# Expert layers of a two-layer backbone: two tables laid side by side, one gather of 8 KB rows a slot

## The diff under test

The two tables are laid out as one of 8 KB rows, u and v of an expert side by side, by a reshaping of the inputs ahead of the launch. One gather a slot brings both halves into a ring of eight double rows, and the lag between u and v is gone: dot, weight, diagonal and weighted sum of a slot follow one another. ScalarE makes each weight by itself (Gelu on one column, a copy scaled by the gate, the diagonal). The queries are issued in 16 slices of 8 matmuls, and the searches and the post-norm are placed at other steps. The double rows take more memory, so the candidates share the scores' buffer and the residual is loaded into z.

```diff
-RING = 12
-DIAGS = 16
-LAG = 32
-AHEAD = 8
-BATCH = 16
-STEPS_BEFORE = 6
+RING = 8
+DIAGS = 8
...
+QUERY_AT = [19 + 8 * j // 3 for j in range(16)]
+SCORE_AT = [QUERY_AT[4 * g + 3] + 3 for g in range(4)]
+SEARCH_AT = {SCORE_AT[n // 4] + 2 + 2 * (n % 4): n for n in range(16)}
+SEARCH_AT.update({72 + 5 * n // 2: 16 + n for n in range(ROUTE_STEPS - 16)})
+EXPS_AT = 72 + 5 * 9 // 2 + 1
...
-        ring, diag = sb("ring", [P, RING, D]), sb("diag", [P, DIAGS, P])
+        ring, diag = sb("ring", [P, RING, 2 * D]), sb("diag", [P, DIAGS, P])
...
-                for at, (which, n) in enumerate(order):
-                    if which == "u" and n % SLOTS == 0 and n:
+                for n in range(N):
+                    if n % SLOTS == 0 and n:
                         pool.wait_ge(slot_ready, n // SLOTS)
-                    if at >= RING:
-                        old, m = order[at - RING]
-                        if old == "u":
-                            pool.wait_ge(dots_done, m + 1)
-                        elif by_vector(m):
-                            pool.wait_ge(dve_used, m // SHARE + 1)
+                    if n >= RING:
+                        old = n - RING
+                        if by_vector(old):
+                            pool.wait_ge(dve_used, old // SHARE + 1)
                         else:
-                            pool.wait_ge(pe_used, earlier(m) + 1)
+                            pool.wait_ge(pe_used, earlier(old) + 1)
                     k = n % SLOTS
-                    gather_row(pool, t["peer_u"] if which == "u" else t["peer_v"], ring[:, at % RING, :],
-                               slot[n // SLOTS % 3][:, k:k + 1]).then_inc(row_in[at % RING], 16)
+                    gather_row(pool, t["peer_uv"], ring[:, n % RING, :], slot[n // SLOTS % 3][:, k:k + 1]).then_inc(row_in[n % RING], 16)
...
-                        mm = pe.matmul(ps[:, y_bank(p) + c, :], diag[:, d % DIAGS, :], ring[:, v_at[n] % RING, c * 512:(c + 1) * 512],
+                        mm = pe.matmul(ps[:, y_bank(p) + c, :], diag[:, d % DIAGS, :], ring[:, n % RING, D + c * 512:D + (c + 1) * 512],
                                        start=(k == 0), stop=(k == SLOTS - 2))
...
-                def gelu(p, j):
-
-                    cols = slice(j * BATCH, (j + 1) * BATCH)
-                    act.wait_ge(dots_done, SLOTS * p + (j + 1) * BATCH)
-                    act.activation(wts[p % 2][:, cols], raw[p % 2][:, cols], ACT.Gelu).then_inc(gelu_done, 1)
...
+                def weight(n):
+
+                    p, k = n // SLOTS, n % SLOTS
+                    col = slice(k, k + 1)
+                    act.wait_ge(dots_done, n + 1)
+                    act.activation(wts[p % 2][:, col], raw[p % 2][:, col], ACT.Gelu).then_inc(gelu_done, 1)
+                    act.wait_ge(gelu_done, n + 1)
+                    act.activation(wts[p % 2][:, col], wts[p % 2][:, col], ACT.Copy, scale=gates[p % 2][:, col]).then_inc(w_ready, 1)
                     if by_vector(n):
                         return
-                    p, k, d = n // SLOTS, n % SLOTS, earlier(n)
-                    act.wait_ge(w_ready, n // BATCH + 1)
+                    d = earlier(n)
+                    act.wait_ge(w_ready, n + 1)
                     if d >= DIAGS:
                         act.wait_ge(pe_used, d - DIAGS + 1)
-                    act.activation(diag[:, d % DIAGS, :], consts["ident"][:], ACT.Copy, scale=wts[p % 2][:, k:k + 1]).then_inc(diag_ready, 1)
+                    act.activation(diag[:, d % DIAGS, :], consts["ident"][:], ACT.Copy, scale=wts[p % 2][:, col]).then_inc(diag_ready, 1)
...
-                for step in range(N + LAG):
+                for step in range(N):
                     p, k = step // SLOTS, step % SLOTS
-                    if p < NT:
-                        dot(step)
-                    if k % BATCH == 2 and 0 < step < N + BATCH and step > BATCH:
-                        weights((step - 2) // BATCH - 1)
+                    dot(step)
+                    if p and 2 <= k < 6:
+                        post(p - 1, k - 2)
+                    if p and 7 <= k < 10:
+                        post(p - 1, k - 3)
...
-                    if step >= LAG and by_vector(step - LAG):
-                        weigh(step - LAG)
-                post_first(NT - 1)
-                post_last(NT - 1)
+                    if step and by_vector(step - 1):
+                        weigh(step - 1)
+                weigh(N - 1)
+                for part in range(7):
+                    post(NT - 1, part)
...
-    r["peer_u"] = a["peer_u"].reshape(DEPTH * EXPERTS, D)
-    r["peer_v"] = a["peer_v"].reshape(DEPTH * EXPERTS, D)
+    r["peer_uv"] = np.stack([a["peer_u"], a["peer_v"]], axis=2).reshape(DEPTH * EXPERTS, 2 * D)
```

More of the change, by code:

```diff
@@ L2038, in route_buffers @@
          "top": sb("top", [P, NS, TOPK]), "topi": sb("topi", [P, NS, TOPK], U32), "topf": sb("topf", [P, NS, TOPK]),
-         "cand": sb("cand", [P, PH, TOPK, TOPK]), "best": sb("best", [P, PH, TOPK]), "pos": sb("pos", [P, PH, TOPK], U32),
+         "best": sb("best", [P, PH, TOPK]), "pos": sb("pos", [P, PH, TOPK], U32),
          "half": sb("half", [P, PH, TOPK], U32), "posf": sb("posf", [P, 2, PH, TOPK]), "i0": sb("i0", [P, PH, TOPK]), "i1": sb("i1", [P, PH, TOPK]),
          "ex": sb("ex", [P, PH, TOPK]), "r8": sb("r8", [P, 2, PH])}
+    b["cand"] = b["sc"][:].rearrange("p a b -> p (a b)").rearrange("p (h k n) -> p h k n", h=PH, k=TOPK)
     return b
@@ L2055, in route_turn, with route_query @@
         tr.then_inc(q["tr_done"], 1)
-def route_queries(pe, r, p, g):
+def route_query(pe, r, p, hp):
     b, q, ps, n, banks = r["b"], r["q"], r["ps"], p - r["first"], r["q_banks"]
-    if g == 0:
+    g, x = hp // 4, hp % 4
+    if hp == 0:
         pe.wait_ge(q["tbT_ready"], 2 * n + 2)
@@ L2064, in route_queries @@
             pe.wait_ge(r["wq_in"], 16)
-    if 4 * n + g >= len(banks):
+    if x == 0 and 4 * n + g >= len(banks):
         pe.wait_ge(q["q_ready"], 4 * n + g - len(banks) + 1)
+    for k in range(KT):
+        mm = pe.matmul(ps[:, banks[g % len(banks)], x * P:(x + 1) * P], r["wq"][:, k, hp * P:(hp + 1) * P], b["tbT"][:, k, :], start=(k == 0), stop=(k == KT - 1))
+    if x == 3:
+        mm.then_inc(q["q_done"], 1)
+def route_queries(pe, r, p, g):
     for x in range(4):
[L2068 to L2071, removed]
+        route_query(pe, r, p, 4 * g + x)
 def route_scores(pe, r, p, g):
@@ L2214, in peer_stage @@
     N = NT * SLOTS
-    order, u_at, v_at = row_order(N)
     kind = lambda p: tiles[p] < CTX_TILES
@@ L2221, in peer_stage @@
         g, bb = sb("g", [P, D]), sb("b", [P, D])
-        ring, diag = sb("ring", [P, RING, D]), sb("diag", [P, DIAGS, P])
+        ring, diag = sb("ring", [P, RING, 2 * D]), sb("diag", [P, DIAGS, P])
         tb, mod, gate, slot, gates = b["tb"], b["mod"], sb("gate", [P, D]), b["slot"], b["gates"]
-        z, hres, y = sb("z", [P, D]), sb("hres", [P, D]), sb("y", [P, D])
+        z, y = sb("z", [P, D]), sb("y", [P, D])
         raw, wts = [[sb(f"{n}{u}", [P, SLOTS]) for u in range(2)] for n in ("raw", "wts")]
@@ L2236, in peer_stage, with row_here @@
             tb_in, mod_in, mod_free, tb_ready, slot_ready, dve_step = [r["q"][n] for n in ("tb_in", "mod_in", "mod_free", "tb_ready", "slot_ready", "dve_step")]
-            def row_here(eng, at):
-                eng.wait_ge(row_in[at % RING], 16 * (at // RING + 1))
+            def row_here(eng, n):
+                eng.wait_ge(row_in[n % RING], 16 * (n // RING + 1))
             @block.gpsimd
             def _(pool):
-                for at, (which, n) in enumerate(order):
-                    if which == "u" and n % SLOTS == 0 and n:
+                for n in range(N):
+                    if n % SLOTS == 0 and n:
                         pool.wait_ge(slot_ready, n // SLOTS)
-                    if at >= RING:
-                        old, m = order[at - RING]
-                        if old == "u":
-                            pool.wait_ge(dots_done, m + 1)
-                        elif by_vector(m):
-                            pool.wait_ge(dve_used, m // SHARE + 1)
+                    if n >= RING:
+                        old = n - RING
+                        if by_vector(old):
+                            pool.wait_ge(dve_used, old // SHARE + 1)
                         else:
-                            pool.wait_ge(pe_used, earlier(m) + 1)
+                            pool.wait_ge(pe_used, earlier(old) + 1)
                     k = n % SLOTS
-                    gather_row(pool, t["peer_u"] if which == "u" else t["peer_v"], ring[:, at % RING, :],
-                               slot[n // SLOTS % 3][:, k:k + 1]).then_inc(row_in[at % RING], 16)
+                    gather_row(pool, t["peer_uv"], ring[:, n % RING, :], slot[n // SLOTS % 3][:, k:k + 1]).then_inc(row_in[n % RING], 16)
                 pool.wait_ge(pe_used, N // SHARE * (SHARE - 1))
@@ L2276, in post_loads @@
                     if p:
```

(102 more changed lines are left out.)

## The program it belongs to

```python
def block(tb):                                   # tb: 128 tokens x 1024
    q = (tb @ w_q).reshape(128, 8, 2, 128)
    s = einsum('thpd,hpnd->thpn', q, keys)
    top_s, top_i = top_k(s, 16)                  # of 128 keys, 16 times
    cand_s, cand_i = all pairs of the two halves # 16 x 16 for each of 8 heads
    best_s, pos = top_k(cand_s, 16)
    idx = take_along_axis(cand_i, pos)           # 8 x 16 = 128 experts a token
    gate = softmax(best_s)
    u = take(u_tab, idx)                         # rows of 1024
    act = gelu(einsum('td,thkd->thk', tb, u))
    v = take(v_tab, idx)
    return einsum('thk,thkd->td', gate * act, v)
# h = LN(alpha * h + gate2 * PEER(LN(h) * (1 + scale2) + shift2)) * g + b
```

## The kernel as it stood

| | |
|---|---|
| time, median of 3 | 6416.2 us (6387.13 to 6432.33) |
| the profiled execution's own time | 6430.9 us |
| its span in the trace | 6429.1 us |
| granted TensorE clock, mean | 0.854 |
| busy: PE / PE weight load / DVE / ACT / POOL | 71% / 41% / 61% / 17% / 49% |
| moved by DMA | 1731.71 MB, of it 1384.97 MB by the software queue of the gathers |

### One profiled run, no edit

The page is one execution under the profiler, slowest core; times in us unless marked ns, Lnnn a source line. Parts: engine busy times, 40 slices in busy tenths (PEclk is TensorE's granted clock), DMA queues, the critical chain, the costliest instruction groups (busy, mean ns, idle before and its releaser), DMA issues. The chain is left out here.

```text
span 6429.1 us, 89454 instructions
## 1 busy us (share of the span) xinstructions
PE 4569.4 (71%) x34598; PEld 2616.0 (41%) x34598; DVE 3921.6 (61%) x7979; ACT 1123.6 (17%) x2637; POOL 3176.3 (49%) x3055
## 2 busy tenths in 40 slices
PE   6888799556676757767666678779965667676666
PEld 3445599332242423324222244459943233242222
DVE  2665443577677775767755456554358767677554
ACT  1333333001010110111100023333311111011000
POOL 0110122037777777777777601103204777767776
PEclk8988899778887888888878888879987888888888
DMA  7745421449989999999999876411146999999998
GB/s 259 249 163 216 150 62 44 173 163 357 376 332 369 356 347 356 349 353 349 357 365 365 319 273 213 140 57 46 51 156 240 359 359 345 362 334 359 362 372 319
DMA packets 570284, 1731.71 MB, mean 269 GB/s; under 512 B 106616, under 2 KB 178856, under 8 KB 565544
## 3 DMA queue, kind: packets, MB, share of 16 engines
q0 software_dynamic: 380160, 1384.97, 57.9%
q1 hardware_dynamic: 159624, 257.07, 11.7%
q10 hardware_dynamic: 30080, 83.96, 3.4%
HBM read 1642.85 MB, written 88.75 MB: 269 GB/s over the span
## 5 line engine op out<-in xcount | busy, mean ns | idle before, releaser
L2312 PE MATMUL pe_ps<-pe_ring,pe_diag 128*128 128x512 f32 x3840 | 2233.5, 730 | 1114.4 <-DMA pe_ring<-in_peer_v,ro_slot 981.7
L2382 DVE SCALAR_TENSOR_TENSOR pe_ring<-pe_ring,ro_tb 128x1024 f32<-128x1024 f32 x1280 | 1562.3, 1226 | 1059.6 <-DMA pe_ring<-in_peer_u,ro_slot 966.0
L2013 POOL DMA_INDIRECT pe_ring<-in_peer_u,ro_slot x1280 | 1390.4, 1086 | 908.8 <-POOLq L2472 518.7
L2312 PEld LDWEIGHTS pe_ps<-pe_ring,pe_diag 128*128 128x128 f32 x3840 | 828.9, 231 | 2478.6 <-issue 2348.3
L2013 POOL DMA_INDIRECT pe_ring<-in_peer_v,ro_slot x1280 | 1462.5, 1143 | 563.0 <-issue 379.6
L906 PE MATMUL pp_ps<-pp_win,pp_uT 128*128 128x439 f32 (+6 forms) x1728 | 605.7, 510 | 28.8 <-issue 27.3
L2394 DVE SCALAR_TENSOR_TENSOR pe_y<-pe_ring,pe_wts,pe_y 128x1024 f32<-128x1024 f32 x310 | 398.1, 1284 | 118.4 <-DMA pe_ring<-in_peer_v,ro_slot 101.2
L906 PEld LDWEIGHTS pp_ps<-pp_win,pp_uT 128*128 128x128 f32 x1728 | 331.3, 198 | 288.9 <-issue 198.8
L1335 POOL TENSOR_TENSOR ch_m<-ch_at,ch_joins 128x256 f32<-128x256 f32 x288 | 204.0, 746 | 475.7 <-DVE ch_at L1629 475.7
L2339 ACT ACTIVATE pe_wts<-pe_raw 128x16 f32<-128x16 f32 x80 | 17.3, 216 | 2037.9 <-DVE pe_ring L2382 1221.6
L2349 ACT ACTIVATE pe_diag<-c_ident,pe_wts 128x128 f32<-128x128 f32 x960 | 303.9, 388 | 349.2 <-issue 213.4
(11 more groups left out here) (361 smaller groups left out, 5261.4 us busy)
## 6 DMA issues: line engine op xcount, KB each, us to landing
pp_win<-in_w_in SPq DMA_DIRECT2D x24, 1756.0 KB, 12.3
at_aw<-in_w_ada SPq DMA_DIRECT2D x10, 4096.0 KB, 12.9
gd_dram<-pp_gout POOLq DMA_DIRECT2D x48, 448.0 KB, 9.0
ch_nat<-gd_dram SPq DMA_DIRECT2D x48, 448.0 KB, 4.2
pe_ring<-in_peer_u,ro_slot POOLq DMA_INDIRECT x1280
pe_ring<-in_peer_v,ro_slot POOLq DMA_INDIRECT x1280
peer_wq<-in_peer_wq ACTq DMA_DIRECT2D x2, 8192.0 KB, 33.7
rw_dram<-pp_out POOLq DMA_DIRECT2D x48, 320.0 KB, 6.2
```

The source lines that it names most:

```text
L2013: return pool.indirect_dma_start(dst, None, table, bass.IndirectOffsetOnAxis(ap=index, axis=0))
L2312: mm = pe.matmul(ps[:, y_bank(p) + c, :], diag[:, d % DIAGS, :], ring[:, v_at[n] % RING, c * 512:(c + 1) * 512], start=(k == 0), stop=(k = ...
L2382: v.scalar_tensor_tensor(row, row, 1.0, tb[p % 2][:], ALU.mult, ALU.mult, accum_out=raw[p % 2][:, k:k + 1]).then_inc(dots_done, 1)
```

## On the chip

Run time went down by 8.2%.

The changed kernel takes 5895.2 us (median of 10 runs, 5877.9 to 5924.2) against 6427.6 us for the kernel before (median of 10): a ratio of 0.918, 95% interval 0.916 to 0.921. That is 532 us or 8.2% less. The profiled execution took 5909.7 us, its span is 5907.9 us.

The account below looks back on a forecast made before the run. It took the gathers' data on the DMA engines (95% busy, 354 GB/s) to bound the expert stages. 6416 us less about 100 for idle DMA time, and a little for 8 KB packets, gave 6310 us, 6080 to 6500 eight times in ten.

Parts of the forecast that it names:

- the idle 5%: Expert stages: DMA engines idle 5% at 354 GB/s; running at 364 GB/s would shrink 3840 us by 3%, about 100 us.
- the sum: Whole kernel: 6416 - 100 us, and a little less for 8 KB packets, giving 6310 us.
- Issues of some 1.1 us, mostly hidden: POOL is 74% busy: GpSimd in the expert stages: issues halve from two of some 1.1 us a slot to one, which lay mostly hidden.
- The dot products wait for the DMA: Expert stages: dot products wait mostly for gathered rows to land, read as the gathers bounding the kernel.
- Rows of 8 KB may bring a little more: Gathers: larger rows may gain a little, unpriced by any row, limited by VectorE's 2.1 us a slot.
- ScalarE's 0.8 us and the chain of some 4 us are covered by the ring: One slot: ScalarE 0.8 us of 3.0, chain some 4 us; eight double rows cover some 24 us.
- The feared 0.15 us a slot for the lost lag: Expert stages: engines wait within a slot, 1280 x 0.15 = 190 us, 6600 us; slower by over 1% given 0.24.

Follow-up runs that it names:

- the 4 KB run: Changed kernel with GpSimd gathering only u rows of 4 KB and SyncE loading v rows by plain DMA from fixed-address blocks: 5992.1 us, ratio 0.931.

## Looking back

### Why the prediction was wrong

The time of 6310 us (6080 to 6500) was forecast and 5895 us measured. The direction was right, the bound was not. A slot below is one chosen expert for each of 128 tokens, that is 128 rows u and 128 rows v; there are 1280.

**What the prediction took for the bound.** It read that the DMA engines were 95% busy at 354 GB/s, that the dot products waited for rows, and concluded that the gathers' data bound the expert stages, so that only the idle 5% and a little of the packets could be won. The step that failed is this reading of the DMA share, and with it the sum, which let the issue taken off GpSimd win nothing. With every gathered row halved to 2 KB, the kernel before took 6499 us instead of 6356, with 671 gathers in 1000 us as against 669. A kernel bound by the gathers' data would have become much faster.

**The main cause.** GpSimd's issuing bound the kernel before. One gather occupied it for 1.08 to 1.14 us in the mean and 0.30 us passed before the next could begin, so two a slot took 2 x (1.11 + 0.30) = 2.83 us, and with 0.15 us of waits for the ring the measured 2.99 us a slot is complete. One gather of 8 KB rows occupies 1.28 + 0.30 = 1.58 us; then the DMA engines bind, at 2.54 us a slot and 418 GB/s. Putting two gathers a slot back, with everything else as changed, took the kernel back to 1.006 (1.004 to 1.009) of the time before. Taking one of the two off GpSimd and giving it to SyncE's queue, with rows of 4 KB, gave 0.931 (0.924 to 0.938). And adding 1.7 us of arithmetic a slot to GpSimd made the changed kernel take 7198 us, slower than before the change.

**"Issues of some 1.1 us, mostly hidden: POOL is 74% busy".** This was the sentence that held the answer and dismissed it. 669 gathers in 1000 us need 669 x 0.30 = 201 us of gaps that no row counts as busy; 74% and 20% are 94%. The row of the v gathers on the page before also said it:

```profile
L2013 POOL DMA_INDIRECT pe_ring<-in_peer_v,ro_slot x1280 | 1462.5, 1143 | 563.0 <-issue 379.6
```

Most of the idle time before them was "issue", not a wait for the ring. "The dot products wait for the DMA" was true and led astray, since a row that is issued late also lands late.

**"Rows of 8 KB may bring a little more".** Right in its sign, too small in its size: the sum gave it some 6 us (6316 rounded to 6310). Rows of 4 KB, with GpSimd out of the way, ran at 408 GB/s and took 5992 us; rows of 8 KB run at 418 GB/s and take 5895 us. So of the 532 us some 80 to 100 go to the larger rows and the fewer DMAs, and the rest, some 430, to the issue taken off GpSimd. The split is an estimate, as the 4 KB run did not scatter its v rows.

**"ScalarE's 0.8 us and the chain of some 4 us are covered by the ring".** Right in the main. ScalarE's three operations take 0.20 + 0.29 + 0.40 = 0.90 us and the matmuls of a row 2.0 us (median) where 1.5 was taken; from the start of the dot product to the last matmul a slot takes 4.5 us (median), and eight places of 2.54 us are 20 us. ScalarE is 35% busy in the stage. TensorE's waits for the diagonals (263 of 1000 us) left the DMA rate at 418 GB/s. The feared 0.15 us a slot for the lost lag did not show; the restructuring without the merged gather cost 0.6%, about 40 us or 0.03 us a slot.

**What was given back.** From the first gather to the last of each stage the traces show 3242 us instead of 3804, 562 us less, while the spans differ by 521. After the start of the last gather of layer 1 the kernel before needed 33 us and the changed one 43. Most of this is that the last packet of the gathers now lands 12.3 us after the last gather's end, where it landed 5.0 us after: GpSimd is done while the ring is still full of rows on their way. Between the last gather of layer 0 and the first of layer 1 lie 1242 us instead of 1210, 32 more; how much of that is the same and how much something else was not followed.

The Trainium skill, "Perfetto Trace Analysis", section "What 'DMA-bound' means", lists the issuing engine's sequencer, solid with DMA slices, as a bound of its own, in which the profiled window is the generation of descriptors and not the movement of data. The trace agrees in part: halving the bytes did not shorten a gather (1.09 and 1.14 us before, 1.08 and 1.30 us with rows of 2 KB, for u and v), but POOL's row was 74% busy and not solid, and only the gaps of 0.30 us filled it. The same page, section "Identifying the Most-Contended Engine", calls the occupancy of the 16 DMA engines misleading; here the share was 0.95 at 354 GB/s on a core that reached 408 GB/s with rows of 4 KB, where the rate alone would give 0.87.

### What to carry to other kernels

Before a stage is called bound by DMA, add up the issuing engine: its busy time plus the gap between two issues times their number. If that comes near the whole time and the engine hardly waits for the buffer, the issues bind, however busy the DMA engines look. Then fewer and larger gathers help, or a second engine that issues what needs no indices; the engine's waits for a free place in the ring, after the change, show that the bound has moved. Take the mean duration of an issue from the trace and not the shortest; here they were 1.11 and 0.93 us.

### What the runs showed of the hardware

- A gather of 128 rows took GpSimd 0.93 to 0.95 us at the least, whether the rows were 2, 4 or 8 KB, and 0.30 us passed to the next. Its mean was 1.1 to 1.4 us, and it was longer where gathers were rarer (1.11 to 1.18 us at 663 to 671 in 1000 us, 1.28 at 394, 1.39 at 279), so crowded gathers are not what stretches it.
- The long gathers lie beside VectorE's operations on two tensors (the dot product, the weighted add, products of tensors): in the kernel before all 539 that took over 1.3 us, in the changed one all 541. In the kernel before, 402 gathers had VectorE busy for less than 0.2 us of their first 0.93 us; they took 0.94 us in the mean and none over 1.07. Beside VectorE's searches (MAX8, FIND_INDEX8) 226 took 0.95 us in the mean, none over 1.3. Of 1497 beside a dot product 30% took over 1.3 us; in the changed kernel it was 54% of 929. No run changed VectorE's work, so the traces show that the two go together, not that one causes the other.
- The busy share of the DMA engines overstates their load when they are fed too slowly. With the same 8 KB rows it was 1.01 at 418 GB/s and 0.85 at 296 GB/s, when GpSimd had additions to do between its gathers; by the rate it would be 0.72. The mean packet of 8 KB took 378 ns there and 316 ns at 418 GB/s. With 4 KB rows it was 0.95 at 354 GB/s.
- With each gather of 8 KB rows cut into two, of 64 rows into 64 partitions each, the kernel took 7925 us and the gathers ran at 223 GB/s in a stretch with the DMA engines fully busy, about half of the 418 to 421 of gathers into 128. The Trainium skill, "SBUF — State Buffer", section "Door 1: The DMA port swizzle (why `[64,N]` ≈ `[32,N]`)", states that partitions 0 to 63 reach eight of the 16 ports and 64 to 127 the other eight. The 223 GB/s agree with eight ports, but other stretches ran faster (276 GB/s from 6400 to 7600 us, up to 343 GB/s in a slice of layer 0's stage), as two such gathers in flight could, and that kernel also fetched each set of 64 rows twice, for two neighbouring slots. No run here separates these.
